# Four-bank gate products and a VectorE sum of the recurrent squares in one hybrid encoder block

### What does this kernel compute?

```python
def rg_lru(xc, w_a, b_a, w_x, b_x, lam):
    ...
    r = jax.nn.sigmoid(jnp.einsum('bsnc,ncd->bsnd', xb, w_a.astype(f32)).reshape(B, S, LRU_WIDTH) + b_a.astype(f32))
    i = jax.nn.sigmoid(jnp.einsum('bsnc,ncd->bsnd', xb, w_x.astype(f32)).reshape(B, S, LRU_WIDTH) + b_x.astype(f32))
    log_a = -LRU_C * r * jax.nn.softplus(-lam.astype(f32))
    a = jnp.exp(log_a)
    u = jnp.sqrt(-jnp.expm1(2.0 * log_a)) * (i * xf)
    ...
    _, h = lax.associative_scan(combine, (a, u), axis=1)
    return h.astype(xc.dtype)

def reference(x, ...):
    ...
        xc = causal_depthwise_conv(x_lru, conv_w[l], conv_b[l])
        y_lru = rg_lru(xc, w_gate_a[l], b_gate_a[l], w_gate_x[l], b_gate_x[l], lru_lambda[l]) * jax.nn.gelu(g_lru)
        y_lru = rms_norm(y_lru, lru_out_g[l])
    ...
```

### Which lines change?

The gate products of blocks 0, 1 and 2 go to four banks (4 to 7), so the four products of one block wait only for the sigmoids of the block before. Block 3 stays on banks 6 and 7, as banks 4 and 5 are then used for the q/k norms. ScalarE's squares of the recurrent output go to `th`: block 0 in the first buffer, each other block in the second. VectorE adds the second into the first after blocks 1, 2 and 3 (three additions of 128x1024), in units 11, 13 and 15. One pair of `ones` products, after unit 15, then sums over partitions; the products after unit 13 are gone. ScalarE's square of block 3 stays in unit 14, and that of block 2 moves from unit 14 to unit 12. The number of staging buffers (`ST = 3`) is the same before and after.

```diff
--- before.py
+++ after.py
@@ -280,6 +280,7 @@
         om_sqrt = sem("om_sqrt")
         y_lru = sem("y_lru")
         y_sq = sem("y_sq")
+        y_acc = sem("y_acc")
         y_norm_mm = sem("y_norm_mm")
         nd_raw = sem("nd_raw")
         y_rms = sem("y_rms")
@@ -389,6 +390,10 @@
         def v_bank(b):
             return b % 4 if b < NB - 2 else b
 
+
+        def gate_bank(j):
+            return 4 + j % 4 if j < 4 * NM - 4 else 6 + j % 2
+
         def through(g):
             return {1: 3, 2: 2}.get(g, g + 1)
 
@@ -458,7 +463,7 @@
             load_unit(5 * NM - 1)
             for jj in range(4 * NM - ST, 4 * NM):
                 sp_.wait_ge(qk_stored[jj % ST], 32 * (jj // ST + 1))
-            sp_.wait_ge(y_norm_mm, 2 * NM)
+            sp_.wait_ge(y_norm_mm, 2)
             load_head(1)
             sp_.wait_ge(group_done, 5 * NB)
             sp_.dma_start(wout_a[:, :, :], w_out[0, 0:2 * P].rearrange("(k p) n -> p k n", p=P)).then_inc(wout_landed, 16)
@@ -544,7 +549,7 @@
 
             for j in range(4 * NM):
                 store_qk(j)
-            pool.wait_ge(y_norm_mm, 2 * NM)
+            pool.wait_ge(y_norm_mm, 2)
             nc.gpsimd.iota(nd[1][:], pattern=[[-1, T]], base=T - P, channel_multiplier=1,
                            allow_small_or_imprecise_dtypes=True).then_inc(nd_raw, 1)
 
@@ -696,13 +701,13 @@
                         else:
                             A(gg[:, m, s * HALF:(s + 1) * HALF], ps[:, (2 * u + s) % 4, :], ACT.Gelu_apprx_tanh).then_inc(lru_evac, 1)
                 else:
-                    if u == 2 * NM + 2 or u == 2 * NM + 6:
+                    if u in (2 * NM + 2, 2 * NM + 4, 2 * NM + 6):
 
                         act.wait_ge(y_lru, NM)
-                        for m in (0, 1) if u == 2 * NM + 2 else (2, 3):
+                        for m in (0, 1) if u == 2 * NM + 2 else (u // 2 - NM,):
                             if m >= 2:
-                                act.wait_ge(y_norm_mm, 2 * m - 2)
-                            A(th[:, m % 2, :], gg[:, m, :], ACT.Square).then_inc(y_sq, 1)
+                                act.wait_ge(y_acc, m - 1)
+                            A(th[:, min(m, 1), :], gg[:, m, :], ACT.Square).then_inc(y_sq, 1)
 
                     for j in (2 * u - 4 * NM, 2 * u - 4 * NM + 1):
                         g = 4 * NM + j
@@ -728,7 +733,7 @@
                         act.wait_ge(gate_mm, j + 1)
                         if m >= 1:
                             act.wait_ge(y_lru, m)
-                        A((r, ig)[gi][:, s * HALF:(s + 1) * HALF], ps[:, 6 + j % 2, :], ACT.Sigmoid,
+                        A((r, ig)[gi][:, s * HALF:(s + 1) * HALF], ps[:, gate_bank(j), :], ACT.Sigmoid,
                           bias=vc[:, (BA, BX)[gi] + m:(BA, BX)[gi] + m + 1]).then_inc(gate_sig, 1)
 
                     act.wait_ge(gate_sig, 4 * m + 4)
@@ -739,7 +744,7 @@
                     act.wait_ge(om_ready, m + 1)
                     A(th[:, m % 2, :], th[:, m % 2, :], ACT.Sqrt).then_inc(om_sqrt, 1)
 
-            act.wait_ge(y_norm_mm, 2 * NM)
+            act.wait_ge(y_norm_mm, 2)
             for s in range(2):
                 A(yr[:, s * HALF:(s + 1) * HALF], ps[:, 6 + s, :], ACT.Sqrt, scale=1.0 / (NM * P), bias=eps[:, 0:1]).then_inc(y_rms, 1)
 
@@ -1001,6 +1006,10 @@
                     unit_low(u + 2)
                 if u < 2 * NM and u % 2 == 0:
                     conv(u // 2)
+                if u in (2 * NM + 3, 2 * NM + 5, 2 * NM + 7):
+
+                    dve.wait_ge(y_sq, (u - 2 * NM + 1) // 2)
+                    V.tensor_tensor(th[:, 0, :], th[:, 0, :], th[:, 1, :], ALU.add).then_inc(y_acc, 1)
                 if u >= 2 * NM:
                     for j in (2 * u - 4 * NM, 2 * u - 4 * NM + 1):
                         j -= 1
@@ -1377,18 +1386,20 @@
                 pe.wait_ge(conv_done, m + 1)
                 for j in range(4 * m, 4 * m + 4):
                     gi, s = j // 2 % 2, j % 2
-                    if j >= 2:
+                    if m == NM - 1 and j % 4 >= 2:
                         pe.wait_ge(gate_sig, j - 1)
-                    mm_(ps[:, 6 + j % 2, :], bd[:, gi, m, :], xc[:, m % 2, s * HALF:(s + 1) * HALF],
+                    elif m > 0:
+                        pe.wait_ge(gate_sig, 4 * m)
+                    mm_(ps[:, gate_bank(j), :], bd[:, gi, m, :], xc[:, m % 2, s * HALF:(s + 1) * HALF],
                         start=True, stop=True).then_inc(gate_mm, 1)
 
-            def y_norm(m):
+            def y_norm():
 
                 pe.wait_ge(gate_sig, 4 * NM)
-                pe.wait_ge(y_sq, m + 1)
+                pe.wait_ge(y_acc, NM - 1)
                 for s in range(2):
-                    mm_(ps[:, 6 + s, :], ones[:], th[:, m % 2, s * HALF:(s + 1) * HALF],
-                        start=(m == 0), stop=(m == NM - 1)).then_inc(y_norm_mm, 1)
+                    mm_(ps[:, 6 + s, :], ones[:], th[:, 0, s * HALF:(s + 1) * HALF],
+                        start=True, stop=True).then_inc(y_norm_mm, 1)
 
 
             for u in range(2, 4 * NM):
@@ -1401,11 +1412,7 @@
                         qk_norm(g - 4 * NM - 1)
                 if u % 2 == 0 and 2 <= u <= 2 * NM:
                     gates(u // 2 - 1)
-                if u == 2 * NM + 5:
-                    y_norm(0)
-                    y_norm(1)
-            y_norm(2)
-            y_norm(3)
+            y_norm()
             qk_norm(4 * NM - 1)
 
             pe.wait_ge(w_low, 5 * NM)
```

### What does the profiler show before the change?

One profiled execution on the slowest core, in us unless ns is written; L12 is line 12 of the kernel. 1 busy time (PEld: TensorE's weight loads), 2 busy tenths in 40 slices (PEclk: granted clock), 3 DMA queues, 4 the chain that ended last, 5 costly groups with the idle time before them and its releaser, 6 DMA issues.

```text
span 1001.5 us, 13326 instructions
## 1 busy us (share of the span) xinstructions
PE 924.9 (92%) x4399; PEld 754.1 (75%) x4400; DVE 655.8 (65%) x879; ACT 507.0 (51%) x741; POOL 123.3 (12%) x163
## 2 busy tenths in 40 slices
PE   4999999999999987999956999999999999999983
PEld 3877767776878876888845788888888888888872
DVE  6655547877839998333247586868776767777650
ACT  7365556343248887232233455646464646566620
POOL 1000000111200110100000011212121212121211
PEclk8999999999999998999975999999999999999996
DMA  8111111448639800443263696979889796969722
GB/s 255 56 43 43 42 43 49 141 143 215 155 105 249 168 2 1 169 148 126 105 231 107 207 325 203 369 237 336 290 285 344 241 364 211 379 196 377 222 42 42
DMA packets 91429, 181.86 MB, mean 182 GB/s; under 512 B 12886, under 2 KB 33411, under 8 KB 91395
## 3 DMA queue, kind: packets, MB, share of 16 engines
q1 hardware_dynamic: 81634, 146.80, 43.5%
q0 software_dynamic: 9760, 34.61, 13.5%
HBM read 150.98 MB, written 30.41 MB: 181 GB/s over the span
## 4 chain that ended last, share of the span: by engine, by line
PE 82%; DVE 6%; ACT 6%; issue 3%; DMA 1%; SPq 0%; POOL 0%; DVEq 0%; ACTq 0%; POOLq 0%
PE ps L1581 40%; PE ps L1336 16%; PE ps L1435 9%; PE ps L1419 4%; PE ps L1565 2%; ACT pr L805 2%; PE ps L1508 1%; DVE pr L1079 1%; PE ps L1469 1%; PE ps L1372 1%; PE ps L1452 1%; PE ps L1588 1%; PE ps L1483 1%; DMA xs_a<-in_x 1%; ACT wT L771 1%
## 5 line engine op out<-in xcount | busy, mean ns | idle before, releaser
L1124 DVE TENSOR_TENSOR wlo<-raw,whi 128x1024 fp32r<-128x1024 f32 x192 | 225.0, 1220 | 48.8 <-ACT whi L851 26.0
L851 ACT ACTIVATE whi<-raw 128x1024 fp32r<-128x1024 f32 x192 | 197.7, 1058 | 75.6 <-PE ps L1581 74.4
L1581 PE MATMUL ps<-whi,xTh 128*128 128x512 f32 x384 | 153.9, 401 | 4.8 <-DVE xTl L1259 4.8
L1581 PE MATMUL ps<-whi,xTl 128*128 128x512 f32 x384 | 152.1, 396 | 0.0
L1581 PE MATMUL ps<-wlo,xTh 128*128 128x512 f32 x384 | 151.1, 393 | 0.0
L1336 PE MATMUL ps<-hnTh,wih 128*128 128x512 f32 x256 | 109.1, 426 | 0.0
L1336 PE MATMUL ps<-hnTl,wih 128*128 128x512 f32 x256 | 101.9, 398 | 0.0
L1336 PE MATMUL ps<-hnTh,wil 128*128 128x512 f32 x256 | 101.7, 397 | 0.0
L1581 PEld LDWEIGHTS ps<-whi,xTh 128*128 128x128 f32 x384 | 72.8, 189 | 20.4 <-DVE xTl L1259 2.8
L1581 PEld LDWEIGHTS ps<-whi,xTl 128*128 128x128 f32 x384 | 72.7, 189 | 16.4
L1581 PEld LDWEIGHTS ps<-wlo,xTh 128*128 128x128 f32 x384 | 72.8, 190 | 15.8
(11 more groups left out here) (279 smaller groups left out, 1600.4 us busy)
## 6 DMA issues: line engine op xcount, KB each, us to landing
raw<-in_w_expert_gate SPq DMA_DIRECT2D x64, 512.0 KB, 6.6
raw<-in_w_expert_up SPq DMA_DIRECT2D x64, 512.0 KB, 5.9
raw<-in_w_expert_down SPq DMA_DIRECT2D x64, 512.0 KB, 8.2
wraw<-in_w_in SPq DMA_DIRECT2D x20, 512.0 KB, 4.6
qk_rows<-st_hi POOLq DMA_DIRECT2D x16, 256.0 KB, 2.4
qk_rows<-st_lo POOLq DMA_DIRECT2D x16, 256.0 KB, 3.2
qs<-qk_rows SPq DMA_DIRECT2D x8, 512.0 KB, 10.0
kh<-qk_rows SPq DMA_DIRECT2D x8, 512.0 KB, 11.9
```

Source lines behind the costliest of these rows:

```text
L851: A(whi[NC * j + c][:].rearrange("p k n -> p (k n)"), raw[:, j, c, :], ACT.Copy).then_inc(hi_ready[j], 1)
L1124: V.tensor_tensor(wlo[NC * j + c][:].rearrange("p k n -> p (k n)"), raw[:, j, c, :], whi[NC * j + c][:].rearrange("p k n -> p (k n)").bitc ...
L1581: last = mm_(ps[:, bank, :], lhs[a][:, n, :], rhs, start=(n == 0 and a == 0 and w is whi), stop=(n == (KD, KD, KE)[j] - 1 and a == 1))
```

### How fast was the old version?

| | us |
|---|---|
| median of 3 runs | 1002.72 |
| lowest and highest | 1001.27, 1003.47 |
| the profiled execution's own time | 1003.28 |
| its span in the profile | 1001.5 |
| TensorE (PE) busy | 924.9 |
| VectorE (DVE) busy | 655.8 |
| ScalarE (ACT) busy | 507.0 |

### What happened to the run time?

The edit hardly moved the run time (+0.21%).

The change made the kernel slightly slower: 1005.76 us (median of 20 runs, 1002.11 to 1007.46) against 1003.59 us for the kernel before (20 runs, 1000.94 to 1007.17). The ratio is 1.0021, with a 95% interval of 1.0012 to 1.0030. The spans of the two profiled executions are 1003.5 and 1001.5 us.

The account below looks back on a forecast made before the run. The prediction took TensorE to set the end from 61 to 248 us, so time leaving its program is gained up to the next wait. Gains of 3.7 + 3.4 + 0.1 = 7.2 us took 1002.7 to 995.5 us, range 993.0 to 998.5.

Parts of the forecast that it names:

- That load keeps its distance to the end of unit 15, so of these 1.7 us I count 0.1: Before the v groups: second `ones` block shrinks from 3.43 to 1.7 us, hidden behind the last weights' load; 0.1 us gained.
- The prediction's own way to the other side: VectorE lacks idle time, q/k norm products wait about 1.2 us each, last weights land several us late: 1005 us; slower 0.02.
- Gate products, 3.7 us expected: Gates of blocks 0, 1 and 2: four banks turn 4.65 into 3.43 us each, 3 x 1.22 = 3.7 us.
- First `ones` block gone, 3.4 us expected: Sum of squares: the first block of `ones` products, 3.43 us on TensorE, goes entirely.
- The three additions "cost nothing": VectorE: three additions of about 1.23 us fill idle time, such as 1.17 us before a reciprocal spent waiting for TensorE.
- The attention after it starts with TensorE and should move forward as a whole.: Attention, behind the changed stretch: it starts with TensorE, so it should move forward as a whole; no separate size given.
- The time of 995.5 us: Whole kernel: 1002.7 less the summed gain of 7.2 us; chance of faster 0.93, within 0.2% 0.05.

### Why was the prediction wrong?

The prediction was 995.5 us, a gain of 7.2 us, with a range of 993.0 to 998.5 us. Measured were 1005.76 us against 1003.59 us, ratio 1.0021 (1.0012 to 1.0030): a small loss.

**Main cause.** The time saved on TensorE ended in a wait for a load that did not come sooner. The products that make v (the v groups, the last of the input projection) need the weights of the last unit, unit 19, and SyncE issues their load behind six loads of 512 KB for attention head 0. In the kernel before, TensorE arrived just as those weights were split, at 247.9 us. With the change it arrived 9.5 us sooner (0.9 us of that by a chance early start of this execution), but the weights landed at 245.7 us instead of 245.5, the v groups began at 248.10 us instead of 248.04, and TensorE idled 9.55 us. With unit 19's load issued ahead of the head's and nothing else altered, the changed kernel took 995.5 us against 1003.1 for the kernel before; the same exchange in the kernel before gave nothing (ratio 0.9998, 0.9989 to 1.0008).

**Why it is a loss and not a draw.** During those 9.55 us the granted clock fell from 1.00 to 0.50, and it stayed low until about 254 us. The first six v groups took 35.95 us instead of 33.13, 2.8 us more: that is about the size of the measured loss (2.2 us; by the interval 1.2 to 3.0). With 38 further products of 128x512 in the wait, their results overwritten, the clock stayed at 1.00, these groups took 33.23 us and the kernel was level with the one before (ratio 1.0001, 0.9991 to 1.0010).

Point by point:

- **The step that failed** is "That load keeps its distance to the end of unit 15, so of these 1.7 us I count 0.1": the last weights were to stay just in time however far TensorE moved ahead. Their load's issue did move forward, from 237.50 to 231.07 us. Its landing did not: the way from issue to landing grew from 8.0 to 14.6 us, because the head's loads ahead of it started only 1.4 us sooner. The prediction took the landing to be bound to the issue, when it was bound to the loads ahead: in five traces with this order it came 20.6 to 22.2 us after the first of them was issued, but 8.0 to 14.6 us after its own issue.
- **The prediction's own way to the other side** named this collision, at 1005 us and with a chance of 0.02 for slower. That its time is close to the measured 1005.76 us is in part luck: the waits of 1.2 us that it gave the q/k norm products did not come (0.5 us in all, as before the change), and the lower clock, which made the loss, was not in it.
- **Gate products, 3.7 us expected.** Right, in mechanism and size: each of the three blocks took 1.2 us less, 3.7 us in all. The trace of the changed kernel shows 4.6 us, but 0.9 us of these lay ahead of the first gate product, where the clock rose sooner in this execution (its first twelve projections took 3.45 us against 4.39). With the gate products alone on four banks the kernel took 999.48 us against 1003.61, 4.1 us less (by the interval 2.1 to 4.9). This half keeps its gain because it lies ahead of everything that the q/k stores and the head's loads depend on, so that these move with it: they and the v groups all came 3.8 us sooner.
- **First `ones` block gone, 3.4 us expected.** The products did go, but this is work that only TensorE had; the q/k stores and the head's loads do not get sooner by it, and so nor does unit 19's landing.
- **The three additions "cost nothing".** For TensorE's norm products that is true: they wait 0.5 us, as before. But the reading behind it failed too. The prediction took VectorE's 1.17 us of idle time before a reciprocal for a wait for TensorE's own work; its row names ScalarE's square root. VectorE and ScalarE run the q/k norms as a loop of 5.9 us a group, which starts late behind the last recurrent block; before the change ScalarE first waits for TensorE at group 11 (2.84 us at 223.55 us), when the store of group 9 has been issued. The 1.17 us were a step of that loop (a store's copy, a square, a root on ScalarE) and not room to spare. Two additions put 2.1 us into it, and with it into the store of group 9, for which the head's loads wait. With the new sum alone, and the gate products on two banks, the kernel became slower by 6.5 us (1010.08 against 1003.61, ratio 1.0061, 1.0041 to 1.0080). Its trace shows attention 5.3 us late: 3.3 us of later weights and 2.0 us of clock. The rest lies within the interval, and its cause stays open. The two halves, 4.1 us faster and 6.5 us slower, add up to about the loss of the whole change.
- **"The attention after it starts with TensorE and should move forward as a whole."** Right, once there is something to pass on: with unit 19's load issued first the v groups began 8.2 us sooner and the span was 8.2 us shorter, 993.3 against 1001.5 us.
- **The time of 995.5 us** was met by that kernel, which gained 7.6 us where 7.2 were forecast, but in part by luck. TensorE's program had become 8.8 us shorter (3.7 for the gates, 3.4 and 1.7 for the `ones` products). The sum let only 0.1 of the 1.7 us through; what held some of it back in that kernel was another wait, 1.1 us for unit 19's split, behind the loop that the third addition had made longer.

### What carries over to other kernels?

When TensorE is sped up ahead of a load, ask what the landing hangs on: the issue, or the loads ahead of it and the event that releases those. A load that arrives "just in time" behind a burst is a second critical path of the same length, and idle time on an engine that turns in a loop with another is not spare. If a saving can end in a wait of several us, count the lower clock after it as a cost, or put the urgent load ahead of the bulky one.

### What did the runs show of the hardware?

The twenty 512 KB loads of weight units took 3.7 us at least and 4.7 us in the median in the changed kernel. The last one took 14.6 us behind six loads of its size issued 4.2 to 7.5 us sooner, beside the stores of the q/k norms, with the 16 DMA engines busy throughout from 225 to 240 us (share 0.98 to 1.04). Issued ahead of the six, it took 5.8 us, and ScalarE's copy did not wait for it. The Trainium skill's page "DMA: Bandwidth & Descriptors", section "Queues, rings and completion order", says that SyncE's transfers go through one ring on each DMA engine and that each engine takes them from it in order; the two runs that differ only in this order are in line with it (995.5 us with the weights' load first, 1005.8 us with it last).

An idle stretch of 9.55 us brought the granted clock to 0.50, and some 6 us of products ran at that level before 1.00 came back. In these 6 us the products started 0.43 us apart instead of 0.23 us. With products put into the stretch the clock stayed at 1.00.
